# Down projection in sixteen smaller slices with a six-unit ring, and early sum rounds on GpSimd

**Trace summary.** One profiled execution on the slowest core, in us unless ns is written; L12 is line 12 of the kernel. 1 busy time (PEld: TensorE's weight loads), 2 busy tenths in 40 slices (PEclk: granted clock), 3 DMA queues, 4 the chain that ended last, 5 costly groups with the idle time before them and its releaser, 6 DMA issues.

```text
span 2440.9 us, 36214 instructions
## 1 busy us (share of the span) xinstructions
PE 2367.4 (97%) x13522; PEld 2130.6 (87%) x13522; DVE 1455.8 (60%) x2564; ACT 901.8 (37%) x1821; POOL 1217.4 (50%) x1492
## 2 busy tenths in 40 slices
PE   7999999999999999999999999999999999988997
PEld 6888888888888888888888899999999998877876
DVE  6623367234762357544776625998777778855536
ACT  5212444224442244324543113653433334512432
POOL 3145530455205631165534378796555557745674
PEclk9999999999999999999999999999999999999999
DMA  3133211231112311223445444323333334677763
GB/s 136 50 102 95 66 35 36 97 98 44 41 53 86 99 41 37 72 93 109 144 150 167 132 146 150 122 76 122 109 113 107 110 118 147 209 253 239 277 218 115
DMA packets 182086, 281.66 MB, mean 115 GB/s; under 512 B 13064, under 2 KB 119400, under 8 KB 181912
## 3 DMA queue, kind: packets, MB, share of 16 engines
q1 hardware_dynamic: 142264, 252.21, 30.7%
q10 hardware_dynamic: 39648, 27.15, 4.2%
HBM read 199.55 MB, written 79.68 MB: 114 GB/s over the span
## 4 chain that ended last, share of the span: by engine, by line
PE 80%; DVE 8%; DMA 4%; DVEq 3%; POOL 2%; ACT 2%; issue 1%; SPq 0%; ACTq 0%; POOLq 0%
PE ps L3109 17%; PE ps L3111 17%; PE ps L3110 17%; PE ps L3155 3%; PE ps L3157 3%; PE ps L3156 3%; PE ps L3335 2%; PE ps L3245 2%; PE ps L3260 2%; PE ps L3355 2%; PE ps L3610 2%; PE ps L3612 2%; PE ps L3611 2%; PE ps L3237 1%; DMA unit_raw<-wdn 1%
## 5 line engine op out<-in xcount | busy, mean ns | idle before, releaser
L3109 PE MATMUL ps<-ht_h,unit_h 128*128 128x512 f32 (+1 forms) x1408 | 508.9, 361 | 0.3 <-issue 0.3
L3111 PE MATMUL ps<-ht_h,unit_l 128*128 128x512 f32 (+1 forms) x1408 | 499.1, 354 | 0.0
L3110 PE MATMUL ps<-ht_l,unit_h 128*128 128x512 f32 (+1 forms) x1408 | 498.9, 354 | 0.0
L1307 POOL TENSOR_TENSOR unit_h<-unit_raw,colt 128x256 fp32r<-128x256 f32 x320 | 204.0, 667 | 352.4 <-DMA unit_raw<-w 352.0
L3111 PEld LDWEIGHTS ps<-ht_h,unit_l 128*128 128x128 f32 x1408 | 266.3, 189 | 37.2
L3109 PEld LDWEIGHTS ps<-ht_h,unit_h 128*128 128x128 f32 x1408 | 266.6, 189 | 36.2 <-issue 0.7
L3110 PEld LDWEIGHTS ps<-ht_l,unit_h 128*128 128x128 f32 x1408 | 266.7, 189 | 35.8 <-issue 0.5
L1311 POOL TENSOR_TENSOR unit_l<-unit_raw,unit_h 128x256 fp32r<-128x256 f32 x320 | 244.5, 795 | 11.7 <-issue 0.4
L3109 PE MATMUL ps<-operands,unit_h 128*128 128x320 f32 (+1 forms) x740 | 230.9, 312 | 1.5 <-POOL sum_l L1479 1.0
L3111 PE MATMUL ps<-operands,unit_l 128*128 128x320 f32 (+1 forms) x740 | 229.7, 310 | 0.0
L3110 PE MATMUL ps<-operands,unit_h 128*128 128x320 f32 (+1 forms) x740 | 229.6, 310 | 0.0
(11 more groups left out here) (369 smaller groups left out, 5754.2 us busy)
## 6 DMA issues: line engine op xcount, KB each, us to landing
unit_raw<-w SPq DMA_DIRECT2D x149, 512.0 KB, 3.7
stage<-f_scratch SPq DMA_DIRECT2D x44, 256.0 KB, 3.9
side_sum_scratch<-stage SPq DMA_DIRECT2D x22, 512.0 KB, 4.1
block_raw<-weight_sum_scratch SPq DMA_DIRECT2D x16, 704.0 KB, 4.4
bw<-exponent_rows_scratch ACTq DMA_DIRECT2D x40, 256.0 KB, 3.6
side_raw<-side_sum_scratch SPq DMA_DIRECT2D x12, 768.0 KB, 6.9
weight_sum_scratch<-s_stage SPq DMA_DIRECT2D x17, 512.0 KB, 4.2
unit_raw<-wdn SPq DMA_DIRECT2D x16, 512.0 KB, 6.1
```

What stands on the lines that cost most here:

```text
L1307: nc.gpsimd.tensor_tensor(unit_h[:, slot, k:k + 2], unit_raw[:, slot, k:k + 2], one_col.unsqueeze(2).to_broadcast([P, 2, P]), ALU.mult)
L3109: mm(out_ap, wh, hi(k + k_first), start=first and k == 0, stop=False, skip_group_check=skip)
L3110: mm(out_ap, wh, lo(k + k_first), start=False, stop=False, skip_group_check=skip)
L3111: ins = mm(out_ap, wl, hi(k + k_first), start=False, stop=last and k == kts - 1, skip_group_check=skip)
```

**Timings so far.**

- median of three runs: 2443.66 us
- profiled execution: 2442.74 us, span 2440.9 us
- PE (TensorE) busy: 2367.4 us, 97%
- DVE (VectorE) busy: 1455.8 us, 60%
- ACT (ScalarE) busy: 901.8 us, 37%
- POOL (GpSimd) busy: 1217.4 us, 50%
- DMA: 281.66 MB, mean 115 GB/s

**Task.**

```python
def encoder_layer(x, ...):
    ...                                             # norm, attention and mLSTM branches, residual
    h2 = rmsnorm(x, pre_ffn_norm)
    a, gate = jnp.split(h2 @ w_ffn_up, 2, axis=-1)  # 1024 -> 2 x 2816
    a = centred_depthwise_conv(a, ffn_conv_w, ffn_conv_b)
    f = jax.nn.gelu(a, approximate=True) * gate
    x = x + rmsnorm(f @ w_ffn_down, post_ffn_norm)  # 2816 -> 1024
    return x
```

**Change tried.** The slices of the 11 tiles become (3, 3, 3, 2) instead of (3, 4, 4), so 16 steps instead of 12. The units of the down stage get a ring of six buffers of their own (six tiles each) instead of four of the general ring. The rounds are cut anew: 15 in the up stage, now summed by GpSimd, two items after their load was issued; 12 late ones, one per step, in one stage buffer instead of two. The weight sums of a step use one buffer and one store. The pieces of the sides are cut smaller and loaded at other places. At the end GpSimd makes four more of the residual adds, and the last column sum is made of two matmuls in place of an add on VectorE and one matmul.

```diff
-SLICES = [(0, 3), (3, 7), (7, HT)]
+SLICES = [(0, 3), (3, 6), (6, 9), (9, HT)]
+DRING = 6
...
-ROUNDS = [("S", 0, 2), ("S", 2, 4)] + [("T", m, r) for m in range(6) for r in range(2)] + [("S", 4, 6), ("S", 6, 7)]
-ROUNDS_LATE = [("T", m, r) for m in range(6, HT) for r in range(2)]
+ROUNDS = [("S", 0, 2), ("S", 2, 4)] + [("T", m, r) for m in range(5) for r in range(2)]
+ROUNDS += [("S", 4, 6), ("S", 6, 8), ("S", 8, 9)]
+ROUNDS_LATE = [("T", m, r) for m in range(5, HT) for r in range(2)]
 LATE_FIRST = 2
-FIRST_SUMS = 2
-PIECES_LONE = {1: (0,), 2: (1,), 3: (2,)}
-PIECES_LAST = ((3,), (4,))
+FIRST_SUMS = 3
+PIECES_LONE = {0: (0,), 1: (1,), 2: (2,), 3: (3,), 4: (4,)}
+PIECES_LAST = ((5,), (6,))
+LOADS_LONE = ((0, 1), (2, 3), (4, 5), (6,), ())
...
-    stage = [at(f"stage{n}", o, [P, 4, 2 * P]) for n, o in enumerate((206976, 16384))]
-    s_stage = [at(f"s_stage{n}", o, [P, 4, 2 * P]) for n, o in enumerate((36864, 40960))]
+    stage = at("stage", 206976, [P, 4, 2 * P])
+    s_stage = at("s_stage", 35840, [P, 4, 3 * P])
+    D_AT = [(12288, 32768), (0, 20480), (3072, 23552), (6144, 26624), (9216, 29696), (15360, 41984)]
...
+            def load_down(d):
                 n, top = divmod(d, 2)
                 p, (a, b) = n // len(SLICES), slice_of(n)
+                if d >= DRING:
+                    sp.wait_ge(s_used, ffn_used(U_DOWN + d - DRING))
+                sp.wait_ge(s_unit[d % SLOTS], down_landed(d - SLOTS))
                 first = 0 if top else 2
-                sp.dma_start(unit_raw[:, slot, 0:2 * (b - a)].rearrange("p (b k) c -> p b (k c)", b=2),
+                sp.dma_start(du_raw[d % DRING][:, 0:2 * (b - a)].rearrange("p (b k) c -> p b (k c)", b=2),
                              wdn[p, first:first + 2, :, a * P:b * P].rearrange("b p c -> p b c")
...
             def store_sums(n):
                 p, (a, b) = n // len(SLICES), slice_of(n)
-                for h, (c, d) in enumerate(((a, a + 2), (a + 2, b))):
-                    sp.wait_ge(w_sum, sums_done(n, 2 + h))
-                    sp.dma_start(s_d[p, :, :, c * P:d * P].rearrange("b p c -> p b c"), s_stage[h][:, :, 0:(d - c) * P]
-                                 ).then_inc(s_sst, 16)
+                sp.wait_ge(w_sum, sums_done(n, 2))
+                sp.dma_start(s_d[p, :, :, a * P:b * P].rearrange("b p c -> p b c"), s_stage[:, :, 0:(b - a) * P]
+                             ).then_inc(s_sst, 16)
...
-            load_piece(9)
-            load_piece(10)
-            load_piece(11)
+            load_down(4)
+            load_down(5)
+            for n in range(9, 15):
+                load_piece(n)
+            load_down(6)
             store_f(ITEMS - 1)
-            load_ffn(U_DOWN + 4)
             sp.wait_ge(s_f[1], stored(1, ITEMS - 1))
-            for n in range(12, N_FIRST):
+            for n in range(15, N_FIRST):
                 load_piece(n)
-            load_ffn(U_DOWN + 5)
-            late = len(ROUNDS_LATE) // 2
-            for n in range(3, STEPS):
-                load_ffn(U_DOWN + 2 * n)
+            load_down(7)
+            late = len(ROUNDS_LATE)
+            for n in range(4, STEPS):
+                r = n - 3 - LATE_FIRST
+                if 0 <= r < late:
+                    store_round(ROUNDS_LATE, r)
+                load_down(2 * n)
+                if 0 <= r + 1 < late:
+                    sp.wait_ge(s_tst, stored_rounds(len(ROUNDS) + r + 1))
+                    load_round(ROUNDS_LATE, r + 1)
                 store_sums(n - 1)
-                load_ffn(U_DOWN + 2 * n + 1)
-                m = n - 2 - LATE_FIRST
-                if 0 <= m < late:
-                    for h in range(2):
-                        store_round(ROUNDS_LATE, 2 * m + h, h)
-                if 0 <= m + 1 < late:
-                    sp.wait_ge(s_tst, stored_rounds(len(ROUNDS), m + 1))
-                    for h in range(2):
-                        load_round(ROUNDS_LATE, 2 * (m + 1) + h, h)
+                load_down(2 * n + 1)
...
+            def stage_sums_pool(r):
+                kind, a, b = ROUNDS[r]
+                width = (b - a) * P if kind == "S" else HALF
+                pool.wait_ge(s_tl, 16 * sum(round_dmas(q) for q in ROUNDS[:r + 1]))
+                x11, x12, x21, x22 = (stage[:, k, 0:width] for k in range(4))
+                g = nc.gpsimd
...
             for i in range(ITEMS):
                 item_lo(i)
-            for j in range(U_DOWN, U_END):
-                unit_lo(j, ffn_tiles(j))
+                if 0 <= i - 2 < len(ROUNDS):
+                    stage_sums_pool(i - 2)
+            for d in range(2 * STEPS):
+                a, b = slice_of(d // 2)
+                pool.wait_ge(s_wh, M_UNITS + U_DOWN + d - 2 * ITEMS + 1)
+                if d // 2 >= FIRST_SUMS:
+                    pool.wait_ge(w_sum, sums_done(d // 2, 1 + d % 2))
+                for k in range(0, 2 * (b - a), 2):
+                    last = nc.gpsimd.tensor_tensor(du_l[d % DRING][:, k:k + 2], du_raw[d % DRING][:, k:k + 2],
+                                                   du_h[d % DRING][:, k:k + 2].bitcast(F32), ALU.subtract)
+                last.then_inc(s_split, 1)
...
+            for k in range(PAIRS, KT):
+                pool.wait_ge(e_yn, k - PAIRS + 1)
+                nc.gpsimd.tensor_tensor(y_of(1, k), y_of(1, k), res_of(1, k), ALU.add).then_inc(e_yp, 1)
...
-                if 0 < i <= len(ROUNDS):
-                    stage_sums(ROUNDS, i - 1, 0, sum(round_dmas(r) for r in ROUNDS[:i]))
...
             pe.wait_ge(g_dve, by_vector("C21", 0))
-            pe.wait_ge(q_acc[2], added(("C21", 3, 1)))
-            sum_y(acc_y["B1"], stat_of(3), ((HALF, BT),))
+            pe.wait_ge(q_acc[2], added(("C21", 2, 1)))
+            mm(stat_of(3), ones[:], acc_y["B1"][:, HALF:BT], start=True, stop=False)
+            pe.wait_ge(q_sq[2], len(SQUARES))
+            mm(stat_of(3), ones[:], sq_y[(added(("C21", 3, 1)) - 1) % 2][:, HALF:BT], start=False, stop=True
+               ).then_inc(n_sum, 1)
```

More of the change, by code:

```diff
@@ L292, in sums_done, with units_landed, down_landed, stored_rounds @@
 def sums_done(n, step):
-    return 4 * ITEMS + 3 * (n - FIRST_SUMS) + step
+    return 4 * ITEMS + 2 * (n - FIRST_SUMS) + step
+def units_landed(k):
+    return sum(n % SLOTS == k for n in range(U_B + B_UP0)) + sum(ffn_slot(n) == k for n in range(U_DOWN))
+def down_landed(d):
+    return 16 * (units_landed(d % SLOTS) + d // SLOTS + 1)
 def block_landed(bl):
-    return 16 * (sum(n % SLOTS == bl % 3 for n in range(U_B + B_UP0)) + sum(ffn_slot(n) == bl % 3 for n in range(U_END))
-                 + bl // 3 + 1)
+    return 16 * (units_landed(bl % 3) + len(range(bl % 3, 2 * STEPS, SLOTS)) + bl // 3 + 1)
 def half_used(n):
     return ffn_used(U_END + BLOCKS_DOWN - 2 + n)
-def stored_rounds(r, late=0):
-    return 16 * (r + 2 * late)
+def stored_rounds(r):
+    return 16 * r
 def ffn_dram(j):
@@ L1126, in load_piece, with load_round @@
                 sp.dma_start(slots_raw[(m, b - a)][:, :, 1], src.rearrange("u p t -> p u t")).then_inc(s_fl[k], 16)
-            def load_round(rounds, r, n):
+            def load_round(rounds, r):
                 kind, a, b = rounds[r]
                 if kind == "S":
-                    sp.dma_start(stage[n][:, :, 0:(b - a) * P], wdn[0, :, :, a * P:b * P].rearrange("b p c -> p b c")
+                    sp.dma_start(stage[:, :, 0:(b - a) * P], wdn[0, :, :, a * P:b * P].rearrange("b p c -> p b c")
                                  ).then_inc(s_tl, 16)
@@ L1136, in load_round, with store_round @@
                     src = f_d[2 * SUBS[a] + k, :, SEQ_A:T].rearrange("p (h r t) -> p h r t", h=2, r=2)
-                    sp.dma_start(stage[n][:, 2 * k:2 * k + 2], src[:, :, b]).then_inc(s_tl, 16)
-            def store_round(rounds, r, n):
+                    sp.dma_start(stage[:, 2 * k:2 * k + 2], src[:, :, b]).then_inc(s_tl, 16)
+            def store_round(rounds, r):
                 kind, a, b = rounds[r]
@@ L1203, in _ @@
                     sp.wait_ge(s_f[1], stored(1, -1))
-                if BOTH <= i < BOTH + 5:
-                    load_piece(i - BOTH)
-                load_ffn(U_ITEM + 2 * i + RING)
+                if BOTH <= i < BOTH + len(LOADS_LONE):
+                    for n in LOADS_LONE[i - BOTH]:
+                        load_piece(n)
+                first = (i == ITEMS - 1) * 2
+                if i < ITEMS - 2:
+                    load_ffn(U_ITEM + 2 * i + RING)
+                else:
+                    sp.wait_ge(g_done, product_done(i, "P2", item_chunks(i)[-1]))
+                    load_down(first)
                 if 0 < i <= len(ROUNDS):
-                    store_round(ROUNDS, i - 1, 0)
+                    store_round(ROUNDS, i - 1)
                 if i == ITEMS - 1:
-                    for n in range(5, 9):
-                        load_piece(n)
-                load_ffn(U_ITEM + 2 * i + RING + 1)
+                    load_piece(7)
+                    load_piece(8)
+                if i < ITEMS - 2:
```

(151 more changed lines are left out.)

76 lines of the change are left out of this document (32 added, 44 removed).

**Predicted.** The down stage was taken to run on its ring's round trip. Steps 5 to 15 us, lone items 2, end 2, less 1 for GpSimd's rounds: together about 12 us, so 2432 us, range 2413 to 2452 us.

**Effect.** Run time stayed within half a per cent, up by 0.42%.

| | before | changed |
|---|---|---|
| median | 2443.88 us (5 runs) | 2452.64 us (5 runs) |
| profiled execution's span | 2440.9 us | 2450.5 us |
| ratio changed / before | | 1.0042, 95% interval 1.0031 to 1.0053 |

A forecast was written before the change was run, and what follows sets the result against it.

The forecast's parts named there:

- the down steps: Down steps, 2120 to 2280 us: TensorE's 24.5 us idle and lowered clock shrink, giving back 5 to 15 us.
- the lone items: Lone items, ahead of the down steps: fewer pieces give back about 2 us.
- the end: Last 41 us of the kernel, with TensorE idle 14 us: about 2 us gained.
- GpSimd's rounds: Early rounds moved to GpSimd, busy 45 of 80 us in up-stage two-chunk items: no gain there, may cost 1 us.
- a ring of six: Down steps: three steps of lead instead of two; alone could remove most idle time and clock loss, some 30 us.
- the single stage buffer: Late rounds: load, sum, store before the next load, about 11 us a step; leaves 15 to 25 us idle.
- The other side that I had named: Down steps: rounds over 12 us each, steps 150 us and more, clock low, 2456 us; chance of slower 0.27.

**Why the prediction was wrong.**

I forecast 2432 us, faster, from a gain of 5 to 15 us in the down steps, 2 us in the lone items, 2 us at the end, and 1 us lost to GpSimd's rounds. The kernel took 2452.64 us instead of 2443.88 us, ratio 1.0042 (1.0031 to 1.0053). The step that failed is the path: the sum has no term for what lies between the last down step and the first block, and so puts it at nothing, where TensorE now stands still for 19.5 us. A second term, GpSimd's rounds, was sized at 1 us and cost about 7.

**The steps: right in mechanism and in gain.** The forecast was that a ring of six takes away much of the waits, and that the single stage buffer gives part of it back, at about 11 us a late round, so that 15 to 25 us of idle time stay. TensorE was idle 15.5 us of the steps, before 24.5 us. The waits for low halves fell from 24.5 to 13.7 us, the granted clock in the steps rose from 0.92 to 0.96, and the steps got 11.8 us shorter (158.5 to 146.7 us). The one buffer did take part in the pace, 9.3 us a round (8.7 with two): load and store land in 3.1 us (median) where I had taken 4.1 and 4.8 us from the trace before. With a second buffer and nothing else changed the steps ended 7.0 us earlier, and the ratio fell to 1.0012. The Trainium skill, page "DMA: Bandwidth & Descriptors", section "Anatomy of one DMA — SWDGE (gpsimd) path", fits the time of one transfer issued by way of GpSimd as about 2.0 us plus its bytes at 436 GB/s; carried over to 512 KB that is an estimate of 3.2 us. The stores here are issued by SyncE, and the twelve of the late rounds took 3.2 us in the median, which agrees; the same stores took 4.8 us in the kernel before, and the last store of weight sums, also 512 KB, took 8.6 us behind three loads of side pieces, which the estimate does not cover.

**What the sum left out, and the main cause: the handover from the steps to the blocks.** TensorE waits 19.5 us in one piece for the first block, more than all the steps gave back. I had added up what happens inside the steps and had not followed SyncE's order past them. Before, the steps were slow enough that the first block's load, issued at 2256.2 us, had its data ready when the last step ended at 2269.3 us. After, the steps end at 2258.9 us, and the load is issued at 2260.4 us: it stands behind the last round's store, the loads of three side pieces and the last store of weight sums, and waits for that store to land (8.6 us), though block 0 does not need those sums. The last sums left for the store at nearly the same time as before (2251.8 us, before 2251.2 us, where the two stores landed in 4.1 us at most), so this chain did not get earlier with the steps.

The load lands after 4.2 us, but ScalarE, which took block 0 ahead of the fourth side piece before the change, now takes that piece first and comes to block 0 only at 2268.1 us, 3.5 us after its data are there. Then GpSimd needs 8.7 us for the low half, before the change 5.4 us. So block 0 was ready 10.7 us later than before (at 2278.2 instead of 2267.5 us: 4.2 us from the later load, 3.3 us more from the load to ScalarE's split, 3.3 us from GpSimd's low half), while the steps ended 10.3 us earlier; before, block 0 had been ready 1.8 us ahead of its use. The two shifts less that reserve are 19.2 of the stall's 19.5 us. So somewhat under half of it is the gain of the steps, which nothing behind them followed, and somewhat over half is block 0 itself coming later. With that load moved ahead of the last store and of the side pieces, and ScalarE's split of block 0 ahead of the fourth piece again, the kernel took 2443.32 us, ratio 1.0009 (1.0000 to 1.0018), and 9.3 us of waits were left of the 19.5. No run moved only one of the two.

With a second stage buffer alone the steps ended 7.0 us earlier and the stall stayed at 19.2 us, with the early rounds back on VectorE alone they ended 7.6 us earlier and it stayed at 20.0 us: its length stays when the steps end earlier. With the second buffer the last store of sums also left 7.4 us earlier (2244.4 instead of 2251.8 us), so here, unlike in the change itself, the chain behind the steps moved along with them.

**GpSimd's rounds: named as 1 us, cost about 7 us.** The forecast goes by a busy time: GpSimd is busy 45 of 80 us in the two-chunk items. What counted was when GpSimd comes to a round: behind the low halves of an item further on. SyncE waits with the store of the round, and behind that store in its queue stands the load of a weight unit. In the two-chunk items there is time enough (from 1400 to 2000 us TensorE is busy 597.8 us in both kernels); at the first lone item the load is 8.2 us later and TensorE stands still for 3.8 us. With the fifteen rounds back on VectorE the kernel took 2443.96 us, ratio 1.0012 (1.0002 to 1.0022), and the steps began 4.9 us earlier. With the rounds left on GpSimd but their stores issued behind the unit's load, the steps began as early (2107.2 us) and the ratio was 1.0019 (1.0009 to 1.0028): most of this cost is the place of the store in the queue. The rest is open.

**The lone items and the end.** With the rounds on VectorE the steps begin at 2107.3 us against 2110.8 us before, 3.5 us from the pieces and the other shifts (forecast 2). At the end I had forecast 2 us; it did not come. From the start of the last matmul of the blocks to the end of the last operation on VectorE both kernels take 10.0 us, and from the first matmul of the blocks to the last instruction 171.6 and 172.0 us. TensorE's waits for the column sums did shrink, from 4.9 to 1.7 us; against it the first ten matmuls or so behind the stall start 0.43 us apart instead of 0.23, about 2 us, in a stretch (2278.4 to 2283.0 us) where the granted clock was 0.50, which is the level of 1.2 GHz, and the kernel ends 1.1 us later behind VectorE's last operation. No run took that part alone.

**The other side that I had named**, twelve rounds at over 12 us each and steps of 150 us and more, is not what happened: 9.3 us and 146.7 us. The time it gave, 2456 us, is near the measured one for another reason.

With all three parts together (block 0 ahead, two stage buffers, the early rounds on VectorE) the kernel took 2431.05 us, ratio 0.9953 (0.9938 to 0.9969): with the costs around them gone, the ring of six, the slices and the pieces do gain. The gain of 11.5 us against the kernel before on the same chip (2442.51 us) is close to the forecast 12 us, but in part by luck: the forecast had the single buffer in it, and this kernel has two.

**What to carry to other kernels.**

When a stage gets faster, follow the issuing queue in program order into the next stage: its first load must leave earlier by as much as the stage ends earlier, and must not wait for a store whose data it does not read; the engines that prepare the data must come to it in the same order. Work that moves to an idle engine changes the time at which its result is there; look at what stands behind that result in an in-order queue before calling the move free. A busy share says nothing on either.

**What the runs showed of the hardware.**

GpSimd's six operations for the low half of a block took 8.7 us while VectorE worked on side pieces, and 3.9 us when it did not; single ones 2254 ns, against 737 ns in the median. Each of the 16 block operations that took over 1.4 us in the changed kernel, and each of the 16 in the kernel before, lies beside one of VectorE's on a side piece. The changed kernel, block operations of GpSimd (the first row eighteen operations, with the side pieces beside it, the second six alone) and VectorE's side pieces at that time:

```profile
2269.50 18.90 POOL L1576 TENSOR_TENSOR block_l<-block_raw,block_h 128x256 fp32r<-128x256 f32 x18 [16.43 <-ACT block_h L1887]
2293.87 3.92 POOL L1576 TENSOR_TENSOR block_l<-block_raw,block_h 128x256 fp32r<-128x256 f32 x6 [5.46 <-ACT block_h L1887]
...
2270.83 5.87 DVE L2957 TENSOR_TENSOR side<-side_raw,side 128x1536 fp32r<-128x1536 f32 x3 [0.88 <-ACT side L1801]
```

The Trainium skill, page "SBUF — State Buffer", section "Who interferes with whom", says that an operation of VectorE on two tensors in SBUF contends with GpSimd's reads; the trace agrees. Against the 3.9 us without a side piece beside it, the 8.7 us for block 0 are 4.8 us more, an estimate of what this costs in the stall; before the change block 0 took 5.4 us. No run took it apart.

The last three stores of weight sums took 5.0, 5.7 and 8.6 us to land. The slowest was the smallest of them, 512 KB against 768 KB, issued behind three loads of side pieces (2 MB together), with the DMA engines 0.90 busy: its place among large transfers was worth more than its size.
